# Low parts of the q and gate weights formed by a negated copy on ScalarE and an adding DMA from DRAM instead of a VectorE subtraction

## The diff under test

For pairs 1 to 7, `w_lo` of the q and gate weights is no longer computed by VectorE. Behind the two rounding copies ScalarE writes `-w_hi` into `w_lo` (two more passes of 128 x 1024), and for each of the two units GpSimd issues a DMA that adds the same weights from DRAM to what stands in `w_lo`. TensorE waits for the completion of that DMA. The loads into `w_raw` that follow now wait for ScalarE's rounding copy, as VectorE no longer reads the buffer. Pair 0, the k and v weights and the output weights stay as they were.

```diff
--- before.py
+++ after.py
@@ -213,6 +213,8 @@
         w_hi_done = [sem(f"w_hi_done_{n}") for n in ("qg", "k", "v")]
         w_split = [sem(f"w_split_{n}") for n in ("qg", "k", "v")]
         piece_split = sem("piece_split")
+        qg_negated = sem("qg_negated")
+        qg_added = [sem(f"qg_added{u}") for u in range(2)]
         cleared = sem("cleared")
         k_done = sem("k_done")
         v_done = sem("v_done")
@@ -262,6 +264,8 @@
 
             if part == K_ and n < GROUP:
                 engine.wait_ge(piece_split, GROUP * (len(PIECES) - 1) + n + 1)
+            elif part == QG_ and n:
+                engine.wait_ge(qg_added[u], 16 * n)
             else:
                 engine.wait_ge(w_split[part], n - GROUP + 1 if part == K_ else len(UNITS[part]) * n + u + 1)
 
@@ -329,7 +333,10 @@
                 before = GROUP - 1 if part == K_ and n == GROUP else n - 1
                 source = (w_qg, w_k, w_v)[part]
                 for u, cols in enumerate(UNITS[part]):
-                    if before >= 0:
+                    if part == QG_ and before >= 1:
+
+                        sp.wait_ge(w_hi_done[QG_], 2 * before + u + 1)
+                    elif before >= 0:
 
                         wait_split(sp, part, before, u)
                     sp.dma_start(w_raw[:, cols], source[n, :, u * DM:(u + 1) * DM]).then_inc(w_loaded[part][u], 16)
@@ -374,7 +381,10 @@
 
                 if e < 5:
                     part, u = ((QG_, 0), (QG_, 1), (K_, 0), (V_, 0), (V_, 1))[e]
-                    wait_split(sp, part, (GROUPS if part == V_ else PAIRS) - 1, u)
+                    if part == QG_:
+                        sp.wait_ge(w_hi_done[QG_], 2 * (PAIRS - 1) + u + 1)
+                    else:
+                        wait_split(sp, part, (GROUPS if part == V_ else PAIRS) - 1, u)
                 else:
                     sp.wait_ge(wo_split, WO_ORDER.index(WO_PLACE[e]) + 1)
                 sp.dma_start(wo_raw(e), w_out[e]).then_inc(wo_loaded[e], 16)
@@ -621,6 +631,13 @@
                 raw, hi = (k1_raw, k1_hi) if p else (t[:, W_COLS[K_]] for t in (w_raw, w_hi))
                 copy(hi[:, PIECES[n]], raw[:, PIECES[n]]).then_inc(w_hi_done[K_], 1)
 
+            def negative_w(p, u):
+                cols = UNITS[QG_][u]
+
+                act.wait_ge(w_hi_done[QG_], 2 * p + u + 1)
+                nc.scalar.activation(w_lo[:, cols], w_hi[:, cols].bitcast(F32), ACT.Copy,
+                                     scale=-1.0).then_inc(qg_negated, 1)
+
             def w_high(n, part, u):
 
                 act.wait_ge(w_loaded[part][u], 16 * (n + 1 - (GROUP if part == K_ else 0)))
@@ -741,6 +758,9 @@
             for step, p, i in STEPS:
                 if step == "split_w":
                     w_high(p, *i)
+                    if p and i == (QG_, 1):
+                        for u in range(2):
+                            negative_w(p, u)
                 elif step == "own":
                     x_high(KT)
                 elif step == "split_wo":
@@ -891,7 +911,7 @@
                         dve.wait_ge(res_hi_done, 1)
                         nc.vector.scalar_tensor_tensor(res_lo, res, ALPHA, res_hi.bitcast(F32), ALU.mult,
                                                        ALU.subtract).then_inc(res_split, 1)
-                elif step == "split_w":
+                elif step == "split_w" and (p == 0 or i[0] != QG_):
                     w_low(p, *i)
                 elif step == "own":
                     x_low(KT)
@@ -962,9 +982,18 @@
             for n in range(len(PIECES)):
                 for p in range(GROUP):
                     piece_low(p, n)
+            def add_w(p, u):
+                cols = UNITS[QG_][u]
+
+                pool.wait_ge(qg_negated, 2 * (p - 1) + u + 1)
+                pool.dma_start(w_lo[:, cols], w_qg[p, :, u * DM:(u + 1) * DM],
+                               accum_op=ALU.add).then_inc(qg_added[u], 16)
+
             for step, p, i in STEPS:
                 if step == "gate" and p < PAIRS - 1:
                     gate(pool, nc.gpsimd, p)
+                elif step == "split_w" and p and i[0] == QG_:
+                    add_w(p, i[1])
```

## The computation

```python
proj = jnp.einsum('bsd,de->bse', x, w_in)          # x (1, 1024, 1024), w_in (1024, 4096), float32
q, k, v, g = jnp.split(proj, 4, axis=-1)           # 16 heads of 64 each
...
z = jnp.einsum('bhqd,bhkd->bhqk', qb, kb) * scale
log_1mb = jnp.where(past, jax.nn.log_sigmoid(-z), 0.0)
rev_cs = lax.cumsum(log_1mb, axis=log_1mb.ndim - 1, reverse=True)
w = jnp.where(past, jnp.exp(jax.nn.log_sigmoid(z) + rev_cs - log_1mb), 0.0)
o = jnp.einsum('bhqk,bhkd->bhqd', w, vb)
...
y = jnp.einsum('bse,ed->bsd', o * jax.nn.silu(g), w_out)
return layer_norm(DEEPNORM_ALPHA * x + y, ln_g, ln_b)
```

## Baseline

| | before |
|---|---|
| time, median of 2 runs | 276.07 us (276.02 to 276.12) |
| the profiled execution: time, span of its slowest core | 277.71 us, 275.6 us |
| spans of the eight cores | 273.1 to 275.6 us |
| granted TensorE clock, mean of a core | 0.991 to 0.995 |
| TensorE matmul busy (share of the span) | 263.2 us (95%) |
| VectorE busy | 171.0 us (62%) |
| ScalarE busy | 134.7 us (49%) |
| GpSimd busy | 27.1 us (10%) |
| HBM read | 27.59 MB |

### Profiler output for the unedited kernel

The page is one execution under the profiler, slowest core; times in us unless marked ns, Lnnn a source line. Parts: engine busy times, 40 slices in busy tenths (PEclk is TensorE's granted clock), DMA queues, the critical chain, the costliest instruction groups (busy, mean ns, idle before and its releaser), DMA issues.

```text
span 275.6 us, 4349 instructions; the slowest of 8 cores (273.1 to 275.6 us)
## 1 busy us (share of the span) xinstructions
PE 263.2 (95%) x1728; PEld 239.9 (87%) x1728; DVE 171.0 (62%) x254; ACT 134.7 (49%) x252; POOL 27.1 (10%) x38
## 2 busy tenths in 40 slices
PE   8969999998999999999999999999999999999990
PEld 8748899997898999988889999988889998899870
DVE  0347770799788944451996914452996819479636
ACT  2464830876469514442946315442855338363520
POOL 1431000000300410002001300002003100000300
PEclk9999999999999999999999999999999999999997
DMA  5989956134804202200182203000395105002002
GB/s 97 287 302 196 337 147 209 38 119 111 262 10 152 78 0 77 77 0 2 39 278 67 76 0 130 26 2 0 108 301 207 71 2 153 0 2 76 2 0 76
DMA packets 8947, 28.39 MB, mean 103 GB/s; under 512 B 992, under 2 KB 1888, under 8 KB 8928
## 3 DMA queue, kind: packets, MB, share of 16 engines
q1 hardware_dynamic: 8928, 28.12, 33.4%
HBM read 27.59 MB, written 0.52 MB: 102 GB/s over the span
## 4 chain that ended last, share of the span: by engine, by line
PE 84%; DVE 7%; DMA 4%; SPq 1%; issue 1%; ACT 1%; DVEq 0%; ACTq 0%
PE ps L394 30%; PE ps L454 29%; PE ps L478 7%; PE ps L554 5%; PE ps L515 4%; PE ps L569 4%; DMA x_raw<-in_xT 4%; PE ps L531 4%; DVE w_lo L787 2%; DVE keep L834 1%; SPq L326 1%; PE ps L492 1%; DVE x_raw L928 1%; DVE k_both L802 1%; DVE vv L849 0%
## 5 line engine op out<-in xcount | busy, mean ns | idle before, releaser
L454 PE MATMUL ps<-w_hi,x_hi 128*128 128x256 f32 x256 | 73.0, 285 | 0.0
L454 PE MATMUL ps<-w_hi,x_lo 128*128 128x256 f32 x256 | 72.4, 283 | 0.0
L454 PE MATMUL ps<-w_lo,x_hi 128*128 128x256 f32 x256 | 72.4, 283 | 0.0
L454 PEld LDWEIGHTS ps<-w_lo,x_hi 128*128 128x128 f32 x256 | 49.0, 191 | 0.5
L454 PEld LDWEIGHTS ps<-w_hi,x_hi 128*128 128x128 f32 x256 | 49.0, 191 | 0.5
L454 PEld LDWEIGHTS ps<-w_hi,x_lo 128*128 128x128 f32 x256 | 49.0, 191 | 0.0
L394 PE MATMUL ps<-x_hi,w_hi 128*128 128x512 f32 x112 | 43.8, 401 | 2.5 <-ACT x_hi L610 2.5
L394 PE MATMUL ps<-x_hi,w_lo 128*128 128x512 f32 x112 | 42.6, 391 | 0.0
L394 PE MATMUL ps<-x_lo,w_hi 128*128 128x512 f32 x112 | 42.6, 392 | 0.1
L787 DVE TENSOR_TENSOR w_lo<-w_raw,w_hi 128x1024 fp32r<-128x1024 f32 x30 | 35.8, 1226 | 10.3 <-ACT w_hi L610 10.3
L610 ACT ACTIVATE w_hi<-w_raw 128x1024 fp32r<-128x1024 f32 (+2 forms) x37 | 36.3, 1017 | 7.0 <-DMA w_raw<-in_w_k 4.3
(11 more groups left out here) (96 smaller groups left out, 415.9 us busy)
## 6 DMA issues: line engine op xcount, KB each, us to landing
w_raw<-in_w_qg SPq DMA_DIRECT2D x16, 512.0 KB, 4.9
w_raw<-in_w_v SPq DMA_DIRECT2D x8, 512.0 KB, 7.7
w_raw<-in_w_out SPq DMA_DIRECT2D x8, 512.0 KB, 7.1
x_raw<-in_xT SPq DMA_DIRECT2D x7, 512.0 KB, 8.3
w_raw<-in_w_k SPq DMA_DIRECT2D x6, 512.0 KB, 5.5
x_raw<-in_xT SPq DMA_DIRECT2D x2, 256.0 KB, 6.4
x_raw<-in_xT_own SPq DMA_DIRECT2D x1, 512.0 KB, 8.9
x_raw<-in_ln_g SPq DMA_DIRECT2D x1, 512.0 KB, 7.7
```

The lines of the kernel that those rows point to most:

```text
L454: mm = nc.tensor.matmul(ps[:, PROJ[kt // 2 % 2], at:at + V_COLS], x, w, start=(k == 0 and product == 0), stop=(k == KT - 1 and product == 2))
```

## A guess before measuring

TensorE was taken to bound the kernel, busy 199.94 of 200 us from 68 to 268 us. The sum 276.1 - 1.3 + 5 + 1.2 gave about 281, put at 282.0 us, 8 times in 10 between 278.5 and 290.0.

## Timing with the edit

New time over old: 1.034, so slower.

| | before | after |
|---|---|---|
| time, median | 276.69 us (10 runs) | 286.13 us (11 runs) |
| ratio to before | | 1.034, 95% interval 1.0317 to 1.0364 |
| spans of the eight cores, profiled execution | 273.1 to 275.6 us | 281.1 to 284.0 us |
| granted TensorE clock, mean of a core | 0.991 to 0.995 | 0.973 to 0.984 |
| VectorE busy | 171.0 us | 154.6 us |

In some executions some of the cores showed a clock of 0.81 to 0.89 and took much longer; the two medians of the table include one such execution each (without it they are 276.57 and 285.99 us), the ratio and every other time in this document leave them out, and of a profile with such cores only the other cores are read.

What follows compares the result with a forecast made beforehand.

Steps and rivals of the forecast that it cites:

- VectorE's relief buys almost nothing: Taking fourteen subtractions, 17 us in all, off VectorE gives at most about 1.3 us, TensorE's idle time near 66 us.
- No room ahead of pair 1's product: Pair 1's rounded weights end at 52.25 us and its product begins at 55.72 us, so added latency there stalls TensorE.
- The pace of the transfer: An adding 512 KB transfer takes 6 to 7 us; pair 1's halves ready near 59.8 and 62 us, TensorE stands about 5.
- A second loss of about 1.2 us from ScalarE's longer queue: Behind pair 2's product, ScalarE, busy 5.03 of 6 us from 82 to 88 us, is pushed about 1.2 us by the negatives.
- From pair 3 on the transfers fit: From pair 3 on, 18 us or more lie between rounded weights and product, enough unless a transfer takes over three times a load.
- The prediction's low case: Adding transfer lands like a plain load, 4.9 us, halves overlapped: stall near 2.5 us, less 1.3, gives 277.5 us.

## Review

### Why the prediction was right

The measured outcome, 286.13 against 276.69 us, is the latency of pair 1's adding transfers ahead of pair 1's q and gate product. TensorE, which from there to 275 us waits less than 2 us more, stood 5.67 to 6.75 us there, and its clock was at half behind the wait. With the transfer for pair 1 alone the kernel took 284.3 us; with it for pairs 2 to 7 alone 276.97 us, against 276.64 us for the kernel before in the same series.

- **VectorE's relief buys almost nothing: right.** The step was that 17 us less work on VectorE is worth at most 1.3 us, the only idle time of TensorE that VectorE caused. VectorE lost 16.4 us, and that wait fell from 1.27 us to between 0.47 and 0.84 us (0.59 us on the slowest core): about 0.6 us gained. Part of that is not VectorE's relief but the late product, which leaves VectorE more time: with the transfer for pair 1 alone the wait was gone.
- **No room ahead of pair 1's product: right.** The step took the end of the rounding copies and the start of the product from the timeline of before, 3.5 us apart. Two passes of 1.0 us and two transfers had to fit into that.
- **The pace of the transfer: mis-sized.** The step was 6 to 7 us for an adding transfer, worked from 4.9 us for a plain load, with the second half ready about 9 us after the first issue; that half set the predicted stand of about 5 us. The first half landed 8.0 to 9.1 us after the first issue, the second 10.5 to 11.5 us. Two terms make the difference. Adding: with a plain write in its place the first half landed 1.0 us sooner and the second 2.2 us (medians), and the DMA engines were busy 1.7 instead of 2.8 us a transfer. Company: with pair 2's load held back the product started 2.1 us sooner, 5.7 to 6.8 us after the first issue. That load had been issued from 2.2 us ahead of the transfers, since the change lets it go as soon as ScalarE has read the buffer. The Trainium skill, "DMA: Bandwidth & Descriptors", section "Anatomy of one DMA — SWDGE (gpsimd) path", gives 2.0 us and bytes / 436e3 for a transfer issued by GpSimd, an estimate of 3.2 us for 512 KB; here even the plain write, beside other traffic, took 6.4 to 8.0 us for its first half, twice that or more, and the measurement decides.
- **The clock: missed.** The prediction had no term for it. After the wait the granted clock on the slowest core was 0.50, 1.2 GHz, for 5.89 us, in which 27 matmuls took 2.7 us more than at 2.4 GHz. That the half clock follows TensorE's idle time was shown by keeping it busy through most of the wait: on seven of eight cores the mean clock was 0.992 to 0.996 instead of 0.973 to 0.984. The Trainium skill, "TensorE: Matmul & The Clock Gate", section "Part 1: The HAM clock gate", tells of a gate that halves the clock after idle time; the trace agrees, with 1.2 GHz behind the wait. But the 2.7 us is not what the clock costs here, because the second half of the weights landed only 10.7 us after the first issue (median): at full clock TensorE would have stood before it. The estimate of its cost is about 1.1 us up to the last matmul of the product. The kernel with TensorE kept busy does not measure it: it took 285.58 us, but in it the second half landed still later, 11.6 us after the first issue.
- **A second loss of about 1.2 us from ScalarE's longer queue: right.** A new wait of 1.07 us stands at 94 us, in the splits behind pair 2's product. It is there with pair 1 on VectorE too (1.06 to 1.09 us at 84 to 85 us), and with the negatives but no adding transfer (1.06 us at 88 us), so it comes with ScalarE's passes. With pair 1 on VectorE the sum stayed small, 276.97 us against 276.64 us, because 1.27 us of waiting turned into 0.83 and 1.07 us. The kernel with the transfer for pair 1 alone has neither wait, and the changed kernel took 1.7 us more.
- **From pair 3 on the transfers fit: right.** The slowest landing in the trace is 13.5 us, the product of these pairs begins 19.7 us or more after the first issue, and from 110 to 275 us TensorE has no idle time.

The predicted 282.0 us was low by 4 us, and the sum behind it, 281.0 us, by 5 us. The sum had 5 us for pair 1's product; its last matmul started 8.3 us later than before (medians). By the landing times alone, at full clock, that would be about 7.2 us: 2.2 us of the miss are the pace of the transfers and 1.1 us the half clock, both estimates. Another 0.7 us is the smaller relief and 0.5 us the kernel before, 276.1 us in the first two executions and 276.6 us in all; about 0.6 us is not assigned, a part of it the three matmuls at half clock behind the product on the slowest core. The prediction's low case, a transfer as fast as a plain load and 277.5 us, left out its own second loss of 1.2 us and should have read about 278.5 us. So the main cause was foreseen, and the range held although the clock was not in it. The passes on ScalarE were not the main cause. With the same fourteen negatives and VectorE adding instead of a transfer the kernel took 279.8 us, but there VectorE, with all its work still to do, waited for ScalarE; in the changed kernel it does not, and with twelve of the fourteen passes and their transfers the time was 276.97 us.

### What to carry to other kernels

Work can be moved from an engine to a transfer only where the product that needs the result is farther away than issue, company and landing together; find the one place in the schedule with the least room and price that one. Here pair 1, whose product was due 2.4 us after the first issue, paid nearly 8 us. Pairs 3 to 7 had 19.7 us or more. Pair 2 had 13.5 us, and its first half landed only 3.1 to 4.2 us ahead of its product; in the kernel with TensorE kept busy, one core waited 1.06 us for its second half. A buffer that comes free sooner starts its next load sooner, and that load then competes with the urgent transfer; holding it back only moved the wait. And a wait of several microseconds on TensorE here had a tail at half clock, whose cost must be read against what else is late at that moment.

### What the runs showed of the hardware

- A 512 KB transfer that adds to SBUF kept the 16 DMA engines busy for 2.8 us, one that writes, from the same queue, for 1.7 us. Two adding ones and the rest of a load filled the engines completely (share 1.03) while moving only 199 GB/s.
- After a wait of 5.67 to 6.75 us on TensorE the clock was at 1.2 GHz on every core, for 5.89 us on core 1. With TensorE kept busy through most of that time and a wait of 2.10 us left, it fell on core 2 (0.50 from 63 to 66 us) and stayed at 2.4 GHz on core 6, whose wait was as long.
- Of two adding transfers issued 0.9 us apart for pair 1 the second landed 2.1 to 2.6 us behind the first; of two plain writes 1.3 to 1.6 us behind.
- GpSimd took 0.9 us to issue each adding transfer (0.86 to 1.0 us), 0.5 to 0.7 us for each plain one.
